# Whole weight tiles for every second tile of the up projection

## The diff under test

In the up projection, `tile_unit` multiplies the tiles with odd `k` as one matmul of 128 columns; those with even `k` stay two matmuls of 64. Other callers of `tile_unit` are as before.

```diff
-            def tile_unit(unit, out, x, x_set=None):
+            def tile_unit(unit, out, x, x_set=None, wide=False):
 
                 w_ = weights(unit).rearrange("p (k c) -> p k c", c=P)
                 for k in range(KD):
                     if x_set and k % HALF_OUT == 0:
                         pe.wait_ge(x_set, k // HALF_OUT + 1)
-                    for part in PARTS:
+                    for part in PARTS if k % 2 == 0 or not wide else (slice(0, P),):
                         ins = pe.matmul(out[part], w_[:, k, part], x[:, k, :], start=k == 0, stop=k == KD - 1)
                 ins.then_inc(used, 1)
...
                     tile_unit(U_UP + 2 * f + part, up_bank(f)[:, part * TW:part * TW + W], z2,
-                              z2_set if f == 0 and part == 0 else None)
+                              z2_set if f == 0 and part == 0 else None, wide=True)
```

## What the kernel has to compute

```python
xn = rmsnorm(h, norm2_g)
up = causal_dwconv(xn @ w_up, conv_w, conv_b)     # w_up: 1024 x 5632
gate_f, val_f = jnp.split(up, 2, axis=-1)
h = h + (jax.nn.silu(gate_f) * val_f) @ w_down    # w_down: 2816 x 1024
```

## Where the time went without the edit

| what | before |
|---|---|
| time, median of 3 runs | 280.0 us |
| the profiled execution: its own time | 282.97 us |
| the profiled execution: span of its slowest core (core 1) | 281.2 us |
| spans of the 8 cores | 272.1 to 281.2 us |
| mean granted TensorE clock of the cores | 0.899 to 0.919 |
| TensorE matmul busy, whole span | 207.8 us (74%) |
| VectorE busy, whole span | 151.6 us (54%) |
| ScalarE busy, whole span | 94.2 us (33%) |
| first up matmul, first down matmul (core 1) | 186.6, 248.7 us |
| last weight load over (core 1) | about 260 us |

### One profiled run, no edit

The page is one execution under the profiler, slowest core; times in us unless marked ns, Lnnn a source line. Parts: engine busy times, 40 slices in busy tenths (PEclk is TensorE's granted clock), DMA queues, the critical chain, the costliest instruction groups (busy, mean ns, idle before and its releaser), DMA issues.

```text
span 281.2 us, 9566 instructions; the slowest of 8 cores (272.1 to 281.2 us)
## 1 busy us (share of the span) xinstructions
PE 207.8 (74%) x3960; PEld 196.4 (70%) x3960; DVE 151.6 (54%) x331; ACT 94.2 (33%) x185; POOL 85.6 (30%) x98
## 2 busy tenths in 40 slices
PE   5967999964976878858767366858557676665995
PEld 5857999954776767746666366857557676664995
DVE  0688969999799599999220202355542524350001
ACT  2783650049384404280423001353421413230000
POOL 1281778899998754345000000000000000000000
PEclk9999999989795999995999889989995959799599
DMA  6999803899009999554068887999997999789001
GB/s 139 287 330 318 285 3 135 132 270 332 2 3 286 305 336 339 193 154 150 2 230 262 261 292 267 287 322 343 302 303 295 287 302 319 296 253 330 24 2 42
DMA packets 12427, 63.42 MB, mean 226 GB/s; under 512 B 1504, under 2 KB 2912, under 8 KB 5728
## 3 DMA queue, kind: packets, MB, share of 16 engines
q1 hardware_dynamic: 11808, 62.02, 69.3%
q10 hardware_dynamic: 576, 0.79, 1.0%
HBM read 61.59 MB, written 1.21 MB: 223 GB/s over the span
## 4 chain that ended last, share of the span: by engine, by line
PE 38%; DVE 29%; issue 20%; ACT 8%; DMA 3%; DVEq 1%; POOL 0%; SPq 0%; ACTq 0%; POOLq 0%
PE ps L1000 19%; PE ps L1210 8%; PE ps L1010 6%; DMA wur<-w_u 3%; DVE scan L780 2%; DVE wul L622 2%; PE ps L1141 2%; DVE w_im L632 1%; ACT red L501 1%; DVE u_s L706 1%; PE ps L1048 1%; DVE tmpn L613 1%; DVE sm L632 1%; DVE scan L773 1%; DVE mod L768 1%
## 5 line engine op out<-in xcount | busy, mean ns | idle before, releaser
L1000 PE MATMUL ps<-z,raw 128*64 128x66 f32 x1408 | 52.4, 244 | 21.8 <-issue 20.7
L1000 PEld LDWEIGHTS ps<-z,raw 128*64 128x64 f32 x1408 | 50.9, 158 | 23.3 <-issue 23.1
L1210 PE MATMUL ps<-act,raw 128*64 128x64 f32 x704 | 23.8, 236 | 5.8 <-issue 5.8
L1210 PEld LDWEIGHTS ps<-act,raw 128*64 128x64 f32 x704 | 23.4, 151 | 6.1 <-issue 6.1
L595 ACT ACTIVATE cv<-ut,cols 128x64 f32<-128x64 f32 x44 | 17.0, 432 | 31.9 <-DVE ut L891 31.9
L937 PE MATMUL ps<-x,wuh 128*128 128x264 f32 (+1 forms) x128 | 21.1, 310 | 5.5 <-DVE x L619 3.4
L900 DVE SCALAR_TENSOR_TENSOR cv<-ut,cols,cv 128x64 f32<-128x64 f32 x88 | 21.2, 282 | 6.6 <-ACT cv L595 5.6
L937 PEld LDWEIGHTS ps<-x,wuh 128*128 128x128 f32 x128 | 18.9, 210 | 6.2 <-issue 6.1
L1000 PE MATMUL ps<-xw,raw 128*64 128x66 f32 x576 | 22.0, 234 | 0.7 <-issue 0.5
L1000 PEld LDWEIGHTS ps<-xw,raw 128*64 128x64 f32 x576 | 19.9, 147 | 3.2 <-issue 3.0
L891 DVE TENSOR_TENSOR ut<-ps,nv 128x132 f32<-128x132 f32 x22 | 6.5, 294 | 25.1 <-PE ps L1000 24.7
(11 more groups left out here) (216 smaller groups left out, 389.0 us busy)
## 6 DMA issues: line engine op xcount, KB each, us to landing
raw<-w_stream SPq DMA_DIRECT2D x50, 1024.0 KB, 8.2
xraw<-x_seq SPq DMA_DIRECT2D x8, 265.0 KB, 8.8
wur<-w_u SPq DMA_DIRECT2D x8, 256.0 KB, 8.8
kvr<-w_kv SPq DMA_DIRECT2D x2, 1024.0 KB, 15.6
u_turn<-u_s SPq DMA_DIRECT2D x1, 928.0 KB, 3.6
uc<-u_turn SPq DMA_DIRECT2D x8, 116.0 KB, 4.5
bt<-scan_bt SPq DMA_DIRECT2D x1, 512.0 KB, 4.1
const<-constants ACTq DMA_DIRECT2D x1, 386.0 KB, 13.3
```

Source lines behind the costliest of these rows:

```text
L1000: ins = pe.matmul(out[part], w_[:, k, part], x[:, k, :], start=k == 0, stop=k == KD - 1)
L1210: ins = pe.matmul(ps[part, b, i * OWN:(i + 1) * OWN], w_[:, m_ * P + part.start:m_ * P + part.stop], hidden[:, k, :], start=k == 0 and i = ...
```

## Measured

New time over old: 1.387, so slower.

The changed kernel takes 388.23 us (median of 4 runs, 386.93 to 390.44) against 280.41 us before in the same series: 1.387 times as long, with a 95% interval of 1.380 to 1.393. It is about 108 us slower; 268 us had been forecast.

The account below looks back on a forecast made before the run. Instruction fetch was taken to bound TensorE: 15.5 us saved in the up projection, capped by a weight stream ending about 5 us sooner, put the down projection's end near 265 instead of 278 us; 267, stated as 268 us, range 262 to 277.

Parts of the forecast that it names:

- waits for the next block of instructions: Up projection on: TensorE's 2.90 us idle after 3.85 us bursts is waiting for instructions queued behind the weight stream.
- The saving: Up projection: 11 blocks become 8.25; at 5.6 us a block, 2.75 fewer are worth 15.5 us.
- the arithmetic grows little: Up projection: split halves cost 60 ns a pass, a whole pass 74 ns; a block computes 5.7 us, inside the fetch.
- 8.25 blocks: Up projection: 1408 matmul records become 1056, so 11 blocks of 128 records become 8.25.
- 74 ns for a whole pass of 66 columns: Up projection: price of a whole pass, scaled by columns from 297 ns for 264 columns.
- adverse case: Up projection: unhidden weight loads add 60 ns on 352 passes, 21 us; kernel about 285 us; slower overall given 0.09.

## Afterwards

### Why the prediction was wrong

The change made the kernel 108 us slower (388.23 against 280.41 us) because TensorE pays for every change between a whole 128x128 tile and a column group of 64, and because the stream that results runs at half clock. Eight changes in each unit, 352 in all, cost 197 ns each at a granted clock of 0.5, and the clock stays there for nearly the whole up projection. The Trainium skill (TensorEngine Tiling (Array Packing), Key Properties) says that changing the tiling mode, not just the tile, drains TensorE. The runs here agree that each change costs time, though none shows the drain itself, and they give the price: in a kernel that alternates by whole units 147 ns on a core at full clock and 197 ns on one at half clock, and again 197 ns at half clock in one that groups the shapes within a unit.

For 42 of the 44 units the account at half clock is as follows, with each price from a kernel other than the changed one:

| part | sum | us |
|---|---|---|
| all passes at the price of a split pass | 672 x 110 ns | 73.9 |
| whole passes, beyond that | 336 x 103.3 ns | 34.7 |
| changes of shape | 336 x 197 ns | 66.2 |
| sum; measured in the changed kernel | | 174.8; 174.72 |

Before the change 70.8 us were spent on the same 42 units, idle time included. The step of the clock can be read from one run in which extra matmuls brought the clock to 1.0 ahead of the changed stage: its first two units took 2.535 us each, later ones 4.19 at 0.5. At full clock throughout, the 42 units would take an estimated 106 us, so the half clock is worth about 68 of the 174.7 us.

Point by point:

- The prediction read the kernel before as held not by TensorE's arithmetic but by waits for the next block of instructions, between bursts of 128 matmul records. The trace bears it out: on its core 1 each of the ten pauses over 0.9 us in the up and down projections ends 2.3 to 2.7 us after a 16 KB packet of the instruction queue starts (packets at 184.23, 191.00 and 203.21 us, TensorE again at 186.58, 193.35 and 205.48), while the weights that it then uses had landed 23 us earlier or more. The idle time did vanish with the change, and the instruction packets fell from 32 to 29 on the page. But it vanished because TensorE became slower than its supply: 128 records take 22.2 us in the changed kernel, where the kernel before got a packet every 6.8 us.
- The saving was mispriced as well: a block of 128 records was put at 5.6 us, from a wrong start of the up stage, where it took 6.7; and a block of the changed kernel was to compute for 5.7 us, already longer than the 5.6 us at which it was counted. By the sum's own terms that moves the forecast by some 3 us only.
- The step that failed is "the arithmetic grows little". By the prediction's terms the up stage had 8.25 blocks of 5.7 us to compute, 47 us; it computed without a break for 183.5 us. The prediction took 74 ns for a whole pass of 66 columns, scaled down from passes of 264. With every tile whole and no changes of shape, a pass took 111.7 ns at full and 213.3 ns at half clock: at 66 columns the time no longer follows the columns. Its weight load was busy the whole time (69.00 of 69.00 us), which points to the load as what sets the pace. Two groups of 64 take 58.5 and 110 ns for the same tile.
- The prediction's adverse case, that a whole tile cannot hide its weight load and costs some 60 ns more a pass, named a real loss and nearly its size at full clock: 111.7 less 58.5 is 53 ns. It was given as the unlikely side, with 285 us for the kernel, and it was the smaller of the two losses in the table (34.7 us at half clock).
- The price of a change of shape was in no term of the sum, and it is the larger loss in the table, 66.2 us. With the four split tiles of each unit first and its four whole ones behind them (the same matmuls, 88 changes instead of 352) the kernel took 337.59 us; with split and whole tiles by whole units (44 changes) it took 316.87 us.
- The clock was taken to stay where it was. In the kernel before it falls to 0.5 after gaps and comes back in the bursts (0.50 from 225 to 230 us, 1.00 from 235 to 240); in the changed kernel it never came back in 175 us of records without a gap, and did so in the down projection, whose tiles are all split (0.89 on average there). Entered at 1.0 behind the extra matmuls, the alternating stream lost it again on all eight cores. Why is open: with the whole tiles replaced by four groups of 32 columns, and as many changes, one core held 1.0 for 64 us.

The trace before held a hint. Between the up units there is one whole float32 matmul of 66 columns (line 1203, two records), with split tiles on both sides. The chain of waits of the kernel before shows it:

```profile
176.02 1.62 PE ps L1000 x48
177.64 0.37 PE ps L1203 x2
178.01 0.85 PE ps L1000 x23
```

One whole tile among split ones takes 0.37 us there, three times the 0.12 us of a split tile (two tiles in 234 ns). Two whole passes of 111.7 ns are 0.22 us of it, and the other 0.15 us is one change of shape at full clock. The change puts 176 such tiles into the stage.

### What to carry to other kernels

Fewer instructions on TensorE can cost more than they save if they change the shape of its tiles: keep one column grouping through a stage, and if two must be used, sort the tiles by shape. For float32 tiles that are used once with few moving columns, two groups of 64 take about half the time of one tile of 128 (58.5 against 111.7 ns a pass here). When a price for a new form is wanted, look in the trace for one that stands among the same neighbours, and not for the same form in a row of its own.

### What was not expected of the hardware

- A busy TensorE need not bring its clock back. With every tile whole, TensorE showed 69.00 of 69.00 us busy on two cores of one execution, one at a granted clock of 1.0 and one at 0.5, and each kept its level through the stage (75.04 and 143.36 us for 672 records). With 16 wide matmuls ahead of the stage, all eight cores held 1.0 and the kernel took 296.16 us, on another chip, instead of 356.33.
- The stream that alternates whole and split tiles lost full clock within about 3 to 10 us, even when it began at 1.0.
- A change between groups of 64 and groups of 32 columns cost nearly as much as one to whole tiles: 178 against 197 ns at half clock and 143 against 147 at full clock, if a pass in quarters costs what one in halves does.
- Cores whose clock stood at 1.0 for all or nearly all of the stage with whole and split tiles alternating by units had spans of 268 to 274 us, at the low end of the 272 to 281 us before: one of them computed 42 units in 63.35 us without a pause, where the kernel before took 70.8 us. The cores at 0.5 in the same execution hid this in the time.
